# Routing a mixture of experts by row blocks, lists ahead of weights, and finer waits at its front

### What is the reference?

```python
h = layer_norm(DEEPNORM_ALPHA * h + mix, ln_mix_g[layer], ln_mix_b[layer])
ffn = hier_moe(h, moe_w_group[layer], moe_w_expert[layer], moe_w_gate[layer], moe_w_up[layer], moe_w_down[layer])
h = layer_norm(DEEPNORM_ALPHA * h + ffn, ln_ffn_g[layer], ln_ffn_b[layer])
...
# hier_moe: T = 256 tokens of 1024, 4 groups of 8 experts, 2 experts for each token
g_prob = jax.nn.softmax((xf @ w_group).astype(jnp.float32), axis=-1)
g_sel = jnp.argmax(g_prob, axis=-1)
g_gate = jnp.take_along_axis(g_prob, g_sel[:, None], axis=-1)[:, 0]
e_logits = (xf @ w_expert).astype(jnp.float32).reshape(T, MOE_GROUPS, MOE_EXPERTS_PER_GROUP)
e_logits = jnp.take_along_axis(e_logits, g_sel[:, None, None], axis=1)[:, 0]
top_p, top_i = lax.top_k(jax.nn.softmax(e_logits, axis=-1), MOE_TOP_K)
top_p = top_p / jnp.sum(top_p, axis=-1, keepdims=True)
weight = (g_gate[:, None] * top_p).reshape(A)
...
h = jax.nn.silu(xb @ w_gate[e]) * (xb @ w_up[e])   # for each expert, on its tokens
return h @ w_down[e]
```

### What does the change do?

The layer norm before a mixture takes the residual's two halves into itself: each half's statistics follow its residual. The router projects each block into a bank of its own, in two halves of the contraction, each behind the copy it needs; the warm matmuls are 4 instead of 12 between the blocks, and 10 and 6 around the last rank matmuls instead of 20 and 6. VectorE finds the two experts of one block and then of the other; the ranks of a block are counted when its mask is there, with the counts in the same place. The gate weights are worked out behind the first pair's lists. Pair 0 turns its weights into another bank, starts its gate matmuls on the first half of the gathered tokens, and waits for the copied weights only at its up matmuls. ScalarE's loads and copies no longer wait for the routing. The removed lines of the old routing are left out here; they stand above.

```diff
-        lg_mm = sig("lg_mm", range(2))
+        lg_mm = sig("lg_mm", range(2), range(2))
-        routed = sig("routed", range(2))
+        chosen, routed = sig("chosen", range(2), range(2)), sig("routed", range(2))
...
+        mxg, fe = m(2, 8), m(2, 8)
...
-        gate_b, up_b, swt_b, th_b, row_b = ps[0], ps[1], ps[0], ps[1], ps[2:4]
+        gate_b, up_b, th_b, row_b = ps[0], ps[1], ps[1], ps[2:4]
+
+        def swt_b(p):
+            return ps[0] if p else ps[1]
+
...
+        rank_b, count_b = [ps[5]], [ps[4]]
...
                 if t:
-                    tensor_warm(e, idle, 12)
+                    tensor_warm(e, idle, 4)
                 for n in range(2):
                     e.wait_ge(*ln_out(s, t, n))
                     tensor_turn(e, s, t, n, turn[n])
-                e.wait_ge(*xT_in(s, t, 1))
-                last = project(e, bank[:, 64 * t:64 * t + 36], lambda k: xT[:, k, t * 128:(t + 1) * 128],
-                               lambda k: wrt[:, l, k, :], range(8))
-            last.then_inc(*lg_mm.up(l))
-            tensor_warm(e, idle, 20)
+                for n in range(2):
+                    e.wait_ge(*xT_in(s, t, n))
+                    last = project(e, bank[t][:, 0:36], lambda k: xT[:, k, t * 128:(t + 1) * 128],
+                                   lambda k: wrt[:, l, k, :], range(4 * n, 4 * n + 4), start=n == 0, stop=n == 1)
+                last.then_inc(*lg_mm.up(l, t))
+        def tensor_ranks(e, l, bank, counts, idle):
+            e.wait_ge(*chosen(l, 0))
+            e.matmul(bank[:, 0:32], triS, mk[:, 0, :], start=True, stop=True)
+            e.matmul(bank[:, 32:64], ones[:, :], mk[:, 0, :], start=True, stop=False)
+            e.matmul(counts[:, 0:32], ones[:, :], mk[:, 0, :], start=True, stop=False)
+            tensor_warm(e, idle, 10)
+            e.wait_ge(*chosen(l, 1))
+            e.matmul(bank[:, 32:64], triS, mk[:, 1, :], start=False, stop=True).then_inc(*rank_mm.up(l))
+            e.matmul(counts[:, 0:32], ones[:, :], mk[:, 1, :], start=False, stop=True).then_inc(*cnt_mm.up(l))
+            tensor_warm(e, idle, 6)
         def tensor_gather(e, l, s):
...
             if p:
                 e.wait_ge(*silu_in(l, p - 1))
             for t in range(2):
-                last = e.transpose(swt_b[:, t * 128:(t + 1) * 128], SW[:, p % 2, t, :], ident)
+                last = e.transpose(swt_b(p)[:, t * 128:(t + 1) * 128], SW[:, p % 2, t, :], ident)
             last.then_inc(*swt_mm.up(l, p))
         def tensor_hidden(e, l, p):
             for s in ((p,) if p < 2 else (p // 2 * 2, p // 2 * 2 + 1)):
                 e.wait_ge(*xg0(l, s))
-                e.wait_ge(*xg1(l, s))
+                if p:
+                    e.wait_ge(*xg1(l, s))
             x = xgT[:, p // 2 % 2, :, 128 * (p % 2):128 * (p % 2) + 128]
             for name, b, done in (("mg", gate_b, gate_mm), ("mu", up_b, up_mm)):
-                if name == "mg":
+                if name == ("mg" if p else "mu"):
                     e.wait_ge(*swt_in(l, p))
-                else:
+                if name == "mu":
                     e.wait_ge(*(hT_in(l, p - 1) if p else flagged(l)))
                 for a in range(2):
+                    if p == 0 and a == 1:
+                        e.wait_ge(*xg1(l, p))
                     e.wait_ge(*ring(name, l, p, a))
                     w = kview(8, 512)(ring.view(name, l, p, a))
                     for k in range(4):
...
                 last.then_inc(*spr_mm.up(l, p))
 
         def tensor_moe(e, l):
-            e.wait_ge(*routed(l))
-            b = ps[0]
-            e.matmul(b[:, 0:32], triS, mk[:, 0, :], start=True, stop=True)
-            e.matmul(b[:, 32:64], ones[:, :], mk[:, 0, :], start=True, stop=False)
-            e.matmul(b[:, 32:64], triS, mk[:, 1, :], start=False, stop=True).then_inc(*rank_mm.up(l))
-            tensor_warm(e, ps[2], 6)
             tensor_gather(e, l, 0)
-            e.matmul(ps[1][:, 0:32], ones[:, :], mk[:, 0, :], start=True, stop=False)
...
-            tensor_router(e, 0, ps[0], (ps[1], ps[4]), ps[6])
+            tensor_router(e, 0, (ps[0], ps[2]), (ps[1], ps[4]), ps[6])
+            tensor_ranks(e, 0, rank_b[0], count_b[0], ps[6])
             tensor_moe(e, 0)
             tensor_attention(e)
             banks = []
-            for what in ("lg", "turn0", "turn1", "idle"):
+            for what in ("lg0", "lg1", "turn0", "turn1"):
                 b, gone = ab.take((what,), routed(1))
                 if gone:
                     e.wait_ge(*gone)
                 banks.append(b)
-            tensor_router(e, 1, banks[0], banks[1:3], banks[3])
+            tensor_router(e, 1, banks[0:2], banks[2:4], ab["acc", 0, 0])
+            rank_b.append(ab["acc", 0, 1])
+            count_b.append(banks[3])
+            tensor_ranks(e, 1, rank_b[1], count_b[1], ab["acc", 0, 0])
...
-            e.copy(SWT[:, p % 2, :, :], swt_b[:, 0:256].rearrange("p (t n) -> p t n", t=2)).then_inc(*swt_in.up(l, p))
+            e.copy(SWT[:, p % 2, :, :], swt_b(p)[:, 0:256].rearrange("p (t n) -> p t n", t=2)).then_inc(*swt_in.up(l, p))
-            e.wait_ge(*routed(l))
...
                 i = e.scalar_tensor_tensor(out=hh, in0=hh, scalar=ALPHA, in1=acc[t][n][:, :], op0=ALU.mult, op1=ALU.add)
                 i.then_inc(*(last if last and t and n else vs.up()))
-        def vector_ln(e, s, t):
+        def vector_ln(e, s, t, acc=None, done=None):
             load = 16 * (1 + ("m0", "f0", "m1", "f1").index(s))
             for n in range(2):
-                e.bn_stats(st[:, t, n, :], h[:, t, n * 512:(n + 1) * 512]).then_inc(*vs.up())
+                hh = h[:, t, n * 512:(n + 1) * 512]
+                if acc:
+                    e.wait_ge(*done(t, n))
+                    e.scalar_tensor_tensor(out=hh, in0=hh, scalar=ALPHA, in1=acc[n][:, :], op0=ALU.mult,
+                                           op1=ALU.add).then_inc(*vs.up())
+                    e.wait_ge(*vs())
+                e.bn_stats(st[:, t, n, :], hh).then_inc(*vs.up())
             e.wait_ge(*vs())
             e.bn_aggr(mv[:, t, :], st[:, t, :, :].rearrange("p a b -> p (a b)")).then_inc(*vs.up())
             e.wait_ge(*vs())
...
+        def vector_largest(e, t, x, mx, mi, fi):
+            e.max(mx[:, t, :], x).then_inc(*vs.up())
+            e.wait_ge(*vs())
+            e.max_index(mi[:, t, :].bitcast(U32), mx[:, t, :], x).then_inc(*vs.up())
+            e.wait_ge(*vs())
+            e.tensor_copy(fi[:, t, :], mi[:, t, :].bitcast(U32)).then_inc(*vs.up())
+            e.wait_ge(*vs())
+        def vector_route(e, l, bank):
+            iota = R("iota")
+            e.memset(gl, LOW).then_inc(*vs.up())
             for t in range(2):
...
+                lg = bank[t][:, 0:36]
+                e.wait_ge(*lg_mm(l, t))
                 e.wait_ge(*vs())
...
+                e.tensor_copy(gl[:, t, 0:4], lg[:, 0:4]).then_inc(*vs.up())
+                e.wait_ge(*vs())
+                vector_largest(e, t, gl[:, t, :], mxg, mi, fi)
+                e.tensor_scalar(gm[:, t, :], iota[:, 0:4], fi[:, t, 0:1], 1.0, ALU.is_equal,
+                                ALU.subtract).then_inc(*vs.up())
+                e.wait_ge(*vs())
+                e4 = el[:, t, :].rearrange("p (g e) -> p g e", g=4)
+                e.scalar_tensor_tensor(out=e4, in0=bc(gm[:, t, :], 2, 8), scalar=-LOW,
+                                       in1=lg[:, 4:36].rearrange("p (g e) -> p g e", g=4), op0=ALU.mult,
+                                       op1=ALU.add).then_inc(*vs.up())
+                e.wait_ge(*vs())
+                vector_largest(e, t, el[:, t, :], mx, mi, fe)
+                e.tensor_scalar(mk[:, t, :], iota[:, 0:32], fe[:, t, 0:1], None, ALU.is_equal).then_inc(*vs.up())
+                e.wait_ge(*vs())
+                e.scalar_tensor_tensor(out=mk[:, t, :], in0=iota[:, 0:32], scalar=fe[:, t, 1:2], in1=mk[:, t, :],
+                                       op0=ALU.is_equal, op1=ALU.add).then_inc(*chosen.up(l, t))
+            e.tensor_tensor(gl[:, :, 0:4], gl[:, :, 0:4], bc(mxg[:, :, 0], 2, 4), ALU.subtract).then_inc(*g_sub.up(l))
+            e.tensor_tensor(s4[:, :, 3], mx[:, :, 1], mx[:, :, 0], ALU.subtract).then_inc(*e_sub.up(l))
+        def vector_gates(e, l):
+            iota32 = bc(R("iota")[:, 0:32], 1, 2)
             e.wait_ge(*g_exp(l))
...
+            e.tensor_reduce(s4[:, :, 1], gl[:, :, 0:4], AXX, ALU.add).then_inc(*vs.up())
+            e.tensor_tensor(oh, iota32, bc(fe[:, :, 1], 2, 32), ALU.is_equal).then_inc(*vs.up())
+            e.wait_ge(*vs())
             e.wait_ge(*e_exp(l))
             e.scalar_tensor_tensor(out=s4[:, :, 5], in0=s4[:, :, 4], scalar=1.0, in1=s4[:, :, 1],
                                    op0=ALU.add, op1=ALU.mult).then_inc(*vs.up())
+            e.tensor_tensor(tmp, mk, oh, ALU.subtract).then_inc(*vs.up())
             e.wait_ge(*vs())
             e.reciprocal(s4[:, :, 6], s4[:, :, 5]).then_inc(*vs.up())
             e.wait_ge(*vs())
```

(72 more changed lines are left out.)

### Where does the old version spend its time?

One profiled execution on the slowest core, in us unless ns is written; L12 is line 12 of the kernel. 1 busy time (PEld: TensorE's weight loads), 2 busy tenths in 40 slices (PEclk: granted clock), 3 DMA queues, 4 the chain that ended last, 5 costly groups with the idle time before them and its releaser, 6 DMA issues.

```text
span 2072.6 us, 20894 instructions
## 1 busy us (share of the span) xinstructions
PE 1957.4 (94%) x8613; PEld 1061.0 (51%) x8625; DVE 658.3 (32%) x1441; ACT 438.2 (21%) x933; POOL 61.0 (3%) x55
## 2 busy tenths in 40 slices
PE   9999999999999979978999999996789999989999
PEld 8888644344443324444444344332455656438873
DVE  3555332111111021225111111102225455425994
ACT  2222201011010001231110011001125333104770
POOL 0000000000000000000000000000000000000110
PEclk9999999999999999989999999998789999999999
DMA  9332248999999994214999999998110313231411
GB/s 389 132 122 112 97 177 358 422 427 428 427 428 427 428 415 194 81 41 185 416 428 428 428 427 428 428 427 357 69 60 22 122 41 122 81 122 41 203 64 79
DMA packets 40210, 522.52 MB, mean 252 GB/s; under 512 B 4384, under 2 KB 6944, under 8 KB 8368
## 3 DMA queue, kind: packets, MB, share of 16 engines
q1 hardware_dynamic: 38240, 514.52, 59.8%
q10 hardware_dynamic: 1872, 6.61, 0.8%
HBM read 520.06 MB, written 1.05 MB: 251 GB/s over the span
## 4 chain that ended last, share of the span: by engine, by line
PE 80%; DMA 10%; DVE 5%; ACT 3%; issue 1%; POOL 1%; DVEq 0%; SPq 0%; ACTq 0%
PE ps L194 34%; PE ps L617 17%; PE ps L640 8%; DMA ring<-in_wu 7%; PE ps L649 4%; PE ps L590 3%; DMA ring<-in_wg 3%; PE ps L1165 1%; PE ps L1036 1%; PE ps L1004 1%; PE ps L988 1%; PE ps L891 1%; PE ps L511 1%; PE ps L1009 1%; PE ps L585 1%
## 5 line engine op out<-in xcount | busy, mean ns | idle before, releaser
L617 PE MATMUL ps<-ring,work 128*64 128x512 f32 x2048 | 449.8, 593 | 16.1 <-DMA ring<-in_wu 13.1
L617 PEld LDWEIGHTS ps<-ring,work 128*64 128x64 f32 x2048 | 148.5, 137 | 310.9 <-issue 287.7
L194 PE MATMUL ps<-xT,ring 128*128 128x272 f32 (+1 forms) x1280 | 300.2, 394 | 2.2 <-DMA ring<-in_w_xz 1.9
L194 PEld LDWEIGHTS ps<-xT,ring 128*128 128x128 f32 x1280 | 245.4, 193 | 48.7 <-issue 4.6
L640 PE MATMUL ps<-ring,work 128*64 128x512 f32 x1024 | 226.8, 595 | 2.3 <-ACT work L1348 2.3
L194 PE MATMUL ps<-ring,xT 128*128 128x256 f32 (+2 forms) x672 | 208.7, 470 | 2.2 <-DVE xT L1983 1.6
L194 PE MATMUL ps<-ring,big 128*128 128x512 f32 x448 | 200.5, 605 | 4.2 <-ACT ring L1587 1.8
L1850 DVE TENSOR_TENSOR work<-work,ps 128x512 f32<-128x512 f32 x32 | 22.0, 687 | 536.2 <-PE ps L617 536.2
L194 PEld LDWEIGHTS ps<-ring,xT 128*128 128x128 f32 x672 | 128.2, 194 | 77.9 <-issue 64.8
L194 PEld LDWEIGHTS ps<-ring,big 128*128 128x128 f32 x448 | 85.4, 194 | 110.8 <-issue 108.4
L640 PEld LDWEIGHTS ps<-ring,work 128*64 128x64 f32 x1024 | 70.7, 137 | 135.8 <-issue 131.7
(11 more groups left out here) (332 smaller groups left out, 1728.5 us busy)
## 6 DMA issues: line engine op xcount, KB each, us to landing
ring<-in_wg SPq DMA_DIRECT2D x64, 2048.0 KB, 19.8
ring<-in_wu SPq DMA_DIRECT2D x64, 2048.0 KB, 22.8
ring<-in_wd SPq DMA_DIRECT2D x64, 2048.0 KB, 22.1
ring<-in_w_odd SPq DMA_DIRECT2D x8, 2048.0 KB, 7.7
ring<-in_w_xz SPq DMA_DIRECT2D x7, 2048.0 KB, 17.4
ring<-in_w_qkv SPq DMA_DIRECT2D x6, 2048.0 KB, 14.7
ring<-in_w_bc SPq DMA_DIRECT2D x4, 2048.0 KB, 15.0
ring<-in_ssm_out SPq DMA_DIRECT2D x4, 2048.0 KB, 8.2
```

The source lines that it names most:

```text
L194: i = e.matmul(bout, lhs(k), rhs(k), start=start and k == ks[0], stop=stop and k == ks[-1])
L617: last = e.matmul(b[64 * j:64 * j + 64, :], x[:, 4 * a + k, 64 * j:64 * j + 64], w[:, 4 * j + k, :], start=a + k == 0, stop=a + k == 4)
```

### How long did it take before?

| what | us |
|---|---|
| time, median of 3 | 2074.5 |
| the profiled execution's own time | 2074.38 |
| its span | 2072.6 |
| PE busy in the span | 1957.4 |
| DVE busy in the span | 658.3 |
| share of the chain that ended last: PE, DMA, DVE | 80%, 10%, 5% |
| statistics of one row block, two halves (L1727) | 1.29 |
| gather of the first pair (L585, 32 matmuls) | 3.84 |

### Faster or slower?

The kernel needs nearly the same time, 0.49% less.

The changed kernel takes 2065.51 us (median of 6, 2063.23 to 2066.67); the kernel before, beside it, 2074.95 us. The ratio is 0.9951, with a 95% interval of 0.9940 to 0.9962: 9.4 us faster, where 12.4 had been forecast, and inside the forecast's range. The profiled execution is the fastest of the six and has a span of 2061.4 us; before it was 2072.6.

The account below looks back on a forecast made before the run. Only a serial chain, from the second block's norm through routing and gather to the first expert matmul, was taken to bound the kernel; 6.7 us in the first mixture and at most 5.7 in the second total 12.4: 2062 us, range 2057.5 to 2068.

Parts of the forecast that it names:

- The logits of the second block 2.5 us earlier: Second mixture's front: earlier half statistics (0.6 us), eight fewer fillers and projection by halves bring logits some 2.5 us forward, to 964.1.
- The masks at 10 us after those transposes: Routing on VectorE: one block needs 13 instructions, 2.4 us, the first block's hidden; second mixture's masks at 966.5, not 972.3.
- The fillers, forecast to give back 0.3 us: Ten fillers ahead of the last rank matmul and six behind it give back about 0.3 us; the first rank matmuls gain it.
- 6.7 had been forecast: Each mixture's front: first expert matmul 6.7 us earlier, near 973.0 in the second mixture.
- About 1 us from the counts, the copied weights and the gathered halves leaving the front: Before the first expert matmul: the counts and the waits for copied weights and both gathered halves leave, about 1 us.
- The gate weights hidden under the gather: In each front, the gates move behind the lists and hide under the 3.8 us gather.
- The fronts' gain would come through to the end: Mixtures end on the weight stream: all 6.7 us come through in the first, at most 5.7 us in the second.
- The way to a slower kernel: 18 fewer fillers lower the granted clock; some 11 us of TensorE work in each front doubles: 2084 us; slower's chance 0.02.

### Why was the prediction right, and where it missed?

The main cause is the order of the routing at the front of both mixtures. VectorE routes one row block while TensorE still turns and projects the other, and the ranks need only the masks and no longer the gate weights, so the last rank matmul can start 10.2 us after the first transposes instead of 15.7. With this routing kept and nearly all the rest of the change put back, the kernel took 2067.3 us, a ratio of 0.9967 (0.9954 to 0.9979), and its two fronts were 19.43 and 19.42 us, against 22.77 and 23.08 before: 7.0 us, where the whole change took 10.1 us from the fronts. With the routing alone put back, the kernel took 2072.5 us, a ratio of 0.9990 (0.9978 to 1.0002): the rest of the change alone is worth about 2 us by the times. By the fronts (19.34 and 21.31 us) it is 5.2 us; part of the difference is the attention, which no edit touches and which took 2.2 us longer in that trace than before. The two gains do not add up: 7.0 and 5.2 make 12.2 us, and together they gave 10.1.

Making the lists ahead of the gate weights, the other half of the new order, had little or no part in it. With the gate weights put back ahead of the lists the gather started 13.6 us after the first transposes, with the clock at 1.00, and in the changed kernel 13.9, with the clock at 0.50 for some 3 us. In the first of these the gather waited 1.29 us for its lists, so at 1.00 the order would be worth about 1.3 us, an estimate.

Point by point, for what was forecast for each front:

- The logits of the second block 2.5 us earlier, from half of the statistics, eight fewer fillers and projection by halves: right. They are read 7.55 us after the first transposes, before it was 10.0.
- The masks at 10 us after those transposes instead of 15.7, by 13 short instructions of VectorE for one block while the other's are hidden: right, 10.2 us. One block's routing took 2.6 us from its read logits to its mask (2.4 forecast). The old routing, counted at 31 instructions, has 32 in the trace; its 5.7 us are right.
- **The fillers, forecast to give back 0.3 us, was the term that was mis-sized.** The ten fillers ahead of the last rank matmul were counted at full clock. In the profiled execution they ran at a granted clock of 0.50 in both fronts and took 4.01 and 3.87 us. The same ten took 2.32 us in both fronts of a run whose clock stayed at 1.00 (the changed kernel with its gate weights moved ahead of the lists). They held the last rank matmul until 12.2 us, and in that run it starts at 10.5: 1.7 us in each front. The first front gained 4.9 us where 6.7 had been forecast, and those 1.7 us are nearly all of the gap. No trace shows the changed kernel's own front at a clock of 1.00, but one allows an estimate: with twelve fillers between the blocks instead of four, a front at 1.00 took 17.44 us with the second block's transposes 1.5 us later, which leaves 16.0 us, where the forecast comes to 16.1. The second front gained 5.2, where its chain had been reckoned at 6.7 and what comes through at 5.7. The fronts give 10.1 us together, the times 9.4, which their interval (7.9 to 12.5 us, from the ratio's) does not tell apart.
- About 1 us from the counts, the copied weights and the gathered halves leaving the front: right. From the gather's start to the first expert matmul it takes 3.99 us, before 5.12. With the counts moved and the two waits kept it took 5.00, so nearly all of it is the waits.
- The gate weights hidden under the gather: right as far as it goes. They end before the first half of the gather is copied out. In the changed kernel they would have fitted ahead of the lists too: VectorE had idled for 2.25 us for the late ranks, and they take 1.7 us.
- The fronts' gain would come through to the end, and no more than 5.7 us of the second's: the gain came through. From the first expert matmul to the last spread the mixtures took 449.6 and 449.7 us, before 450.5 and 450.1. The bound of 5.7 us was never reached, as the second front gained 5.23. It had been counted to 983.1 us; the weight load that ends the pause was issued at 983.36, so it should have been about 6.0. Whether the weight stream or TensorE carried it to the end was not told apart: both restart earlier by the same amount.
- The way to a slower kernel, that 18 fillers fewer let the clock fall: the clock did fall, the price was far too high. The forecast named a fall after PE had idled; in the changed kernel it came while PE was busy. The kernel before with 4 and 10 fillers in place of 12 and 20 fell to 0.50 in both fronts, which grew to 25.2 and 25.3 us; it took 2077.7 us, a ratio of 1.0009 (0.9998 to 1.0020), but its first fall came before the missing fillers would have run. In the changed kernel the low clock costs about 1.7 us a front, an estimate from the two starts of the rank matmul above, since it lasts some 3 us and falls mostly on the fillers. The forecast had it double 11 us of work.

The fillers can't simply be dropped to win that back. With 3 in place of the 10, the rank matmul started 1.9 us earlier, but the clock was low in the gather, which took 4.4 us instead of 3.84, and the kernel took 2066.2 us.

What makes the clock fall stays open. In the changed kernel it fell 8.5 and 8.2 us after the last projection of the mixer, and up to there PE was busy for 89 to 100% of each microsecond but one (76%), mostly with transposes and with 36-column and 32-column matmuls. The outcome differs from trace to trace for one and the same TensorE program: it fell in two of two fronts of the changed kernel and in none of two with the gate weights moved on VectorE. The fall at 4.2 us in the kernel before with fewer fillers, ahead of any that it lacks, says the same. So a fall in one trace can't be put down to an edit. The Trainium skill, in TensorE: Matmul & The Clock Gate, "What's actually happening", says of the clock's rise early in a kernel that its moment varies from run to run. What these traces show to vary is a fall in the middle of one.

Over all eight traces, it fell in 7 of 10 fronts with 4 fillers between the blocks and in 1 of 6 with 12. That leans towards the fillers, but chance alone would give a split as uneven that way about 6 times in 100, and the kernels differ in more than the fillers. How many would hold the clock, and what that would gain, stays open.

### What carries over to other kernels?

When a serial front is routed block by block, count the work that hides behind the other block's projection, and look at what stands in the in-order queue ahead of the matmul that ends the chain: a filler there is free only if it ends before that matmul's operand arrives, at half clock too. When fillers are moved or cut, read the granted clock of the stretch in more than one trace before the time is put down to them. A gain that is the sum of small waits is best checked by marks inside the trace, as the stretches that nobody touched varied by more than the terms.

### What did the runs show of the hardware that had not been expected?

- In the changed kernel the granted clock went from 1.00 to 0.50 at 8.5 and 8.2 us into a stretch in which PE was busy for 89 to 100% of each microsecond but one (76%). In another trace, with the same TensorE program, it stayed at 1.00 in both fronts.
- The attention stretch between the mixtures, which no kernel edits, took from 191.7 us (the changed kernel) to 196.1 us (with 12 fillers between the blocks). It holds a stretch at a granted clock of 0.50 whose length and place differ from trace to trace (17 to 21 us in five of them).
- With 3 fillers in place of 10 the low clock did not vanish but fell on the gather: it began later in the first front (10.9 us instead of 8.5) and lasted twice as long in the second.
